# Attention heads in pairs on the tensor engine: row halves for the logits, column halves for the weighted values

### Which function is being tuned?

```python
HEAD_DIM = 64
# layer 0: heads 0-7 MLA (a head contracts over 64 + 32 here padded to 128 rows), heads 8-15 sliding window
s = einsum('bqhd,bkhd->bhqk', q, k) * scale     # + mask or relative bias
p = softmax(s, axis=-1)                          # sliding window: with one sink logit per head
o = einsum('bhqk,bkhd->bqhd', p, v)
# layer 1: heads 0-7 MoBA (with 256 positions: causal softmax + bias), heads 8-15 stick-breaking
z = einsum('bqhd,bkhd->bhqk', qc, k) * scale
log_1m = where(past, log_sigmoid(-z), 0.0)
after = cumsum(log_1m, reverse=True) - log_1m
w = where(past, exp(log_sigmoid(z) + after), 0.0)
o = einsum('bhqk,bkhd->bqhd', w, v)
h = h + concat(heads) @ w_out                    # then the experts: h = h + hier_moe(rms_norm(h))
```

### What does the change do?

TensorE works on pairs of heads. `logits` makes the first product of both heads and then the second product of both, so that products on rows 0 to 63 and on rows 64 to 127 follow each other in turn (the first eight heads of layer 0 use all rows). `turned_weights` does the transposes of both heads. `weighted` waits for the copies of both, then makes the first value product of both heads and the second of both, in turn on the two column halves of the array. In one turn TensorE issues the logits of pair i+1, then the transposes and the values of pair i-1. `sc`, `pr` and `nm` get four buffers for three, logits four PSUM banks for three, the outputs two for three. ScalarE copies the turned weights of head i-4 (before: i-2) after the exponential of head i, and VectorE copies the outputs of head i-6 (before: i-4).

```diff
--- before.py
+++ after.py
@@ -204,11 +204,11 @@
         v1 = sb("v1", [P, TT, 512])
         v2 = sb("v2", [P, TT, 512])
         bias = sb("bias", [P, HEADS, BLK])
-        sc = sb("sc", [P, 3, BLK])
-        pr = sb("pr", [P, 3, BLK])
+        sc = sb("sc", [P, 4, BLK])
+        pr = sb("pr", [P, 4, BLK])
         cs = sb("cs", [P, 2, BLK])
         pt = sb("pt", [P, 2, BLK])
-        nm = sb("nm", [P, 3, 10])
+        nm = sb("nm", [P, 4, 10])
         nsink = sb("nsink", [P, HEADS])
         st = sb("st", [P, 16])
         lg = sb("lg", [P, TT, GROUPS + EXPERTS])
@@ -282,10 +282,10 @@
                 for i in range(12):
                     B.plan(("in1", i), (4 + i) % 8)
             for n in range(2 * HEADS):
-                B.plan(("s", l, n), n % 3)
-                B.plan(("t", l, n), 3 + n % 2)
+                B.plan(("s", l, n), n % 4)
+                B.plan(("t", l, n), 4 + n % 2)
                 if n % 2 == 0:
-                    B.plan(("o", l, n // 2), 5 + (n // 2) % 3)
+                    B.plan(("o", l, n // 2), 6 + (n // 2) % 2)
             for i in range(4):
                 B.plan(("out", l, i), i)
             for b in range(4):
@@ -360,10 +360,7 @@
 
         def pv_done(eng, l, n):
 
-            if n % 2 == 0:
-                eng.wait_ge(sem("pv_even"), HEADS * l + n // 2 + 1)
-            else:
-                B.read(eng, ("o", l, n // 2))
+            B.read(eng, ("o", l, n // 2))
 
         def is_sb(l, n):
 
@@ -824,13 +821,13 @@
                     in1_reads(act, nc.scalar, 1)
 
 
-                for i in range(2 * HEADS + 2):
+                for i in range(2 * HEADS + 4):
                     if i < 2 * HEADS:
-                        j = i % 3
+                        j = i % 4
                         if not is_sb(l, i):
                             act.wait_ge(sem("max_ready"), 2 * HEADS * l + i + 1)
-                            if i >= 3:
-                                B.read(act, ("t", l, i - 3))
+                            if i >= 4:
+                                B.read(act, ("t", l, i - 4))
                             nc.scalar.activation(pr[:, j, 0:T], sc[:, j, 0:T], ACT.Exp, bias=nm[:, j, 0:1],
                                                  accum_out=nm[:, j, 2:3])
                             ins = nc.scalar.activation(pr[:, j, T:BLK], sc[:, j, T:BLK], ACT.Exp,
@@ -843,13 +840,13 @@
                         else:
 
                             B.taken(act, ("s", l, i))
-                            B.read(act, ("t", l, i - 3))
+                            B.read(act, ("t", l, i - 4))
                             nc.scalar.activation(pr[:, j, :], sc[:, j, :], ACT.Sigmoid, scale=-1.0)\
                               .then_inc(sem("left_ready"), 1)
                             nc.scalar.activation(sc[:, j, :], sc[:, j, :], ACT.Sigmoid)\
                               .then_inc(sem("share_ready"), 1)
-                    if i >= 2:
-                        n = i - 2
+                    if i >= 4:
+                        n = i - 4
                         src = B.read(act, ("t", l, n))
                         if n >= 2:
                             pv_done(act, l, n - 2)
@@ -975,12 +972,12 @@
                 else:
                     in1_reads(dve, V, 0)
 
-                for i in range(2 * HEADS + 6):
+                for i in range(2 * HEADS + 7):
                     if i < 2 * HEADS:
-                        j = i % 3
+                        j = i % 4
                         src = B.read(dve, ("s", l, i))
-                        if i >= 3 and not is_sb(l, i - 3):
-                            dve.wait_ge(sem("exp_ready"), 2 * HEADS * l + i - 2)
+                        if i >= 4 and not is_sb(l, i - 4):
+                            dve.wait_ge(sem("exp_ready"), 2 * HEADS * l + i - 3)
                         if l == 0 and i < HEADS:
                             scale, add = MLA_SCALE, c("causal")
                         elif l == 0:
@@ -1008,7 +1005,7 @@
                             ins.then_inc(sem("max_ready"), 1)
                     n = i - 1
                     if is_sb(l, n) and n < 2 * HEADS:
-                        j = n % 3
+                        j = n % 4
                         if n == HEADS:
                             step(dve, V.memset(after[:, BLK:BLK + 1], 1.0))
                         dve.wait_ge(sem("left_ready"), n - HEADS + 1)
@@ -1029,7 +1026,7 @@
                         V.tensor_scalar(pr[:, j, 0:T], pr[:, j, 0:T], nm[:, j, 6:7], None, ALU.mult)
                         V.tensor_scalar(pr[:, j, T:BLK], pr[:, j, T:BLK], nm[:, j, 7:8], None, ALU.mult)\
                          .then_inc(sem("p_ready"), 1)
-                    n = i - 4
+                    n = i - 6
                     if n >= 1 and n % 2 == 1 and n < 2 * HEADS:
                         src = B.read(dve, ("o", l, n // 2))
                         ins = V.tensor_copy(oT[:, n // 2, :], src[:, 0:T])
@@ -1223,46 +1220,56 @@
                         return v2[:, tt, HD * (n % 2):HD * (n % 2) + HD]
                     return (v1 if n < HEADS else v2)[:, tt, (n % HEADS) * HD:(n % HEADS + 1) * HD]
 
-                def logits(n):
-                    if l == 0 and n < HEADS and n % 2 == 0:
-                        B.taken(pe, ("mq", n // 2))
-                    if n == HEADS:
+                def logits(pair):
+                    if l == 0 and pair < HEADS // 2:
+                        B.taken(pe, ("mq", pair))
+                    if pair == HEADS // 2:
                         for key in ([("swq", 0), ("swq", 1), "swk", "swv"] if l == 0
                                     else [("in1", i) for i in range(6, 12)]):
                             B.taken(pe, key)
-                    q_, k_ = operands(n)
-                    o = B.begin(pe, ("s", l, n))
-                    mm(o[:, 0:T], q_[:, P:T], k_, True, True)
-                    B.written(mm(o[:, T:BLK], q_[:, 0:P], k_[:, 0:P], True, True), ("s", l, n))
-
-                logits(0)
-                for i in range(2 * HEADS + 3):
-                    if i + 1 < 2 * HEADS:
-                        logits(i + 1)
-                    n = i - 2
-                    if 0 <= n < 2 * HEADS:
+                    both = (2 * pair, 2 * pair + 1)
+                    outs = [B.begin(pe, ("s", l, n)) for n in both]
+                    for n, o in zip(both, outs):
+                        q_, k_ = operands(n)
+                        mm(o[:, 0:T], q_[:, P:T], k_, True, True)
+                    for n, o in zip(both, outs):
+                        q_, k_ = operands(n)
+                        B.written(mm(o[:, T:BLK], q_[:, 0:P], k_[:, 0:P], True, True), ("s", l, n))
+
+                def turned_weights(pair):
+                    for n in (2 * pair, 2 * pair + 1):
                         if is_sb(l, n):
                             pe.wait_ge(sem("sb_ready"), n - HEADS + 1)
                         else:
                             pe.wait_ge(sem("p_ready"), 2 * HEADS * l + n + 1)
-                        w = pr[:, n % 3, :]
+                        w = pr[:, n % 4, :]
                         o = B.begin(pe, ("t", l, n))
                         nc.tensor.transpose(o[:, 0:P], w[:, T:BLK], ident)
                         nc.tensor.transpose(o[:, P:2 * P], w[:, 0:P], ident)
                         ins = nc.tensor.transpose(o[:, 2 * P:3 * P], w[:, P:2 * P], ident)
                         B.written(ins, ("t", l, n))
-                    n = i - 3
-                    if n >= 0:
+
+                def weighted(pair):
+                    both = (2 * pair, 2 * pair + 1)
+                    o = B.begin(pe, ("o", l, pair))
+                    for n in both:
                         B.taken(pe, ("t", l, n))
+                    for n in both:
                         p0 = HD * (n % 2)
-                        o = B.begin(pe, ("o", l, n // 2)) if n % 2 == 0 else bank[B.at[("o", l, n // 2)][0]]
                         mm(o[p0:p0 + HD, 0:T], values(n, 0), pt[:, n % 2, 0:T], True, True)
+                    for n in both:
+                        p0 = HD * (n % 2)
                         ins = mm(o[p0:p0 + HD, P:T], values(n, 1), pt[:, n % 2, T:BLK], False, True,
                                  skip_group_check=True)
-                        if n % 2 == 0:
-                            ins.then_inc(sem("pv_even"), 1)
-                        else:
-                            B.written(ins, ("o", l, n // 2))
+                    B.written(ins, ("o", l, pair))
+
+                logits(0)
+                for i in range(HEADS + 1):
+                    if i + 1 < HEADS:
+                        logits(i + 1)
+                    if i >= 1:
+                        turned_weights(i - 1)
+                        weighted(i - 1)
 
                 for i in range(4):
                     tt, hf = i // 2, i % 2
```

### What does the profiler show before the change?

The page is one execution under the profiler, slowest core; times in us unless marked ns, Lnnn a source line. Parts: engine busy times, 40 slices in busy tenths (PEclk is TensorE's granted clock), DMA queues, the critical chain, the costliest instruction groups (busy, mean ns, idle before and its releaser), DMA issues.

```text
span 876.1 us, 10394 instructions
## 1 busy us (share of the span) xinstructions
PE 787.9 (90%) x4012; PEld 482.7 (55%) x4012; DVE 247.3 (28%) x743; ACT 163.2 (19%) x338; POOL 10.6 (1%) x11
## 2 busy tenths in 40 slices
PE   6970799699999999999799999997999999999995
PEld 5850564465455646545486846644654654655462
DVE  2320560522223223222300034513521322232133
ACT  2010560310110121111200034312112111101202
POOL 1000200000000000000000000000000000000000
PEclk9995799899999999999899995599999999999998
DMA  9996721439999999999825250205099999999951
GB/s 363 269 168 191 264 97 39 154 150 416 369 393 417 416 422 391 419 412 418 356 96 191 98 192 0 73 25 192 22 417 386 405 418 413 397 418 412 415 226 50
DMA packets 41679, 240.19 MB, mean 274 GB/s; under 512 B 4440, under 2 KB 4600, under 8 KB 23344
## 3 DMA queue, kind: packets, MB, share of 16 engines
q1 hardware_dynamic: 39152, 233.11, 65.9%
q0 software_dynamic: 2240, 6.30, 5.0%
q10 hardware_dynamic: 256, 0.37, 0.1%
HBM read 235.56 MB, written 4.19 MB: 274 GB/s over the span
## 4 chain that ended last, share of the span: by engine, by line
PE 81%; another core or an unknown queue 8%; DVE 3%; ACT 3%; issue 2%; POOL 1%; DMA 1%; DVEq 0%; ACTq 0%; POOLq 0%
PE bank L566 53%; PE bank L1088 24%; PE bank L1104 1%; ACT L401 1%; PE bank L1250 1%; DMA rw<-in_router 1%; DVE hT L548 1%; ACT sil L401 1%; PE bank L562 1%; DVE u L912 1%; PE bank L1251 1%; PE bank L1252 1%; POOL qk L758 1%; ACT u L786 0%
## 5 line engine op out<-in xcount | busy, mean ns | idle before, releaser
L566 PEld LDWEIGHTS bank<-v,u 128*128 128x128 f32 x512 | 124.2, 334 | 6.2 <-issue 3.3
L566 PE MATMUL bank<-v,u 128*128 128x128 f32 x512 | 122.9, 399 | 0.0
L566 PE MATMUL bank<-ring,hT 128*32 128x512 f32 x512 | 97.4, 647 | 16.4 <-DVE hT L548 16.4
L566 PE MATMUL bank<-ring,bias 128*32 128x512 f32 x896 | 107.7, 598 | 0.0
L399 ACT ACTIVATE bias<-bank 128x512 f32<-128x512 f32 x64 | 38.2, 597 | 327.7 <-PE bank L566 327.7
L1088 PE MATMUL bank<-uT,ring 128*128 128x256 f32 x400 | 87.5, 380 | 0.0
L566 PEld LDWEIGHTS bank<-con,bias 128*128 128x128 f32 x512 | 60.8, 191 | 40.2 <-issue 40.2
L1088 PEld LDWEIGHTS bank<-uT,ring 128*128 128x128 f32 x400 | 76.2, 191 | 11.0 <-issue 0.7
L566 PEld LDWEIGHTS bank<-ring,hT 128*32 128x32 f32 x512 | 24.5, 117 | 76.6 <-issue 67.8
L566 PE MATMUL bank<-con,bias 128*128 128x32 f32 x512 | 66.1, 278 | 0.0
L566 PE MATMUL bank<-bias,v 128*128 128x512 f32 x128 | 63.0, 615 | 0.2
(11 more groups left out here) (145 smaller groups left out, 589.9 us busy)
## 6 DMA issues: line engine op xcount, KB each, us to landing
ring<-in_down SPq DMA_DIRECT2D x64, 1024.0 KB, 10.4
ring<-in_gate SPq DMA_DIRECT2D x56, 1024.0 KB, 8.4
ring<-in_up SPq DMA_DIRECT2D x56, 1024.0 KB, 10.4
ring<-in_stream SPq DMA_DIRECT2D x12, 2048.0 KB, 13.2
qk<-in_gate SPq DMA_DIRECT2D x8, 1024.0 KB, 15.0
qk<-in_up SPq DMA_DIRECT2D x8, 1024.0 KB, 17.0
bias_rows<-rows POOLq DMA_DIRECT2D x2, 1536.0 KB, 64.1
ring<-in_stream SPq DMA_DIRECT2D x2, 1024.0 KB, 8.6
```

Of the source, the lines that this page charges most:

```text
L566: return nc.tensor.matmul(o, lhsT, rhs, start=start, stop=stop, **kw)
```

### What were the times without the change?

| | before |
|---|---|
| median of 3 runs | 873.46 us (873.02 to 874.53) |
| span of the profiled execution | 876.1 us |
| TensorE busy | 787.9 us (90%) |
| VectorE busy | 247.3 us (28%) |
| ScalarE busy | 163.2 us (19%) |
| chain that ended last, by engine | PE 81%, another core or an unknown queue 8%, DVE 3%, ACT 3% |
| first logits to first record of the output projection, layer 0 | 92.83 to 127.83 us |
| the same, layer 1 | 516.20 to 572.21 us |

### What happened to the run time?

The kernel now needs 2.9% more time.

| | before | after |
|---|---|---|
| median | 873.71 us (873.02 to 874.53, 4 runs) | 899.35 us (895.47 to 900.11, 4 runs) |
| ratio | | 1.0292, 95% interval 1.0261 to 1.0323: slower |
| profiled execution, its time | 874.53 us | 895.47 us |
| its span | 876.1 us | 893.7 us |
| its TensorE busy | 787.9 us (90%) | 765.3 us (86%) |

The kernel became 25.6 us slower by the medians. The profiled execution is the fastest of the four after the change: the span grew by 17.6 us from the one trace to the other, and what the other three executions lost more is in no trace.

What follows compares the result with a forecast made beforehand. TensorE set the pace before; the change was to make each pair one serial loop through TensorE, VectorE and ScalarE. Terms: 11 + 2 + 6 - 3 = 16 us slower, so 889 us, range 875 to 900 us.

Steps and rivals of the forecast that it cites:

- That the array can be shared: Sliding-window heads: two heads overlap on TensorE's array, seven records touching 0.15 us instead of two in 0.20 us.
- That the sharing saves little: Per pair of heads: at most one logits and one value product saved, about 0.8 us each at full clock.
- The loop, 6.0 us a pair at the upper clock: Layer 0 sliding-window pairs: logits 0.8, maximum 0.94, ScalarE 2 x 1.6, values 0.8, handovers 0.3; 6.0 us against 4.24 before.
- six loops: Layer 0's six sliding-window pairs, each a serial loop: a cost of 11 us.
- the unshared logits and the start: Layer 0: the first eight heads contract over all 128 rows and save no logits; with the start, 2 us more.
- The clock in layer 0, 6 us: TensorE idles about half of each loop, its clock falls for part of the stage: up to 10 us, 6 taken.
- Layer 1 gives back 3 us: Layer 1 heads at half clock: 7.2 us for a pair against 7.6, six loops give back 3 us.
- The sum, 16 us against 25.6: Whole kernel: 11 + 2 + 6 - 3 = 16 us slower, reaching the end since later work starts when attention ends.
- The way to the other side, 868 us, if the clock stayed up in both layers: Denser array keeps clock up: layer 1 gives back 12 us or more, layer 0 costs 8; 868 us; chance of faster 0.1.

### Why was the prediction right, and where its sum was not?

The prediction was slower, 889 us with a range of 875 to 900. The kernel took 899.35 us, within the range, at its upper end; one of its four executions took 900.11.

**Main cause.** The new order of work makes one closed loop per pair of heads. TensorE makes the values right after the transposes, so it waits for ScalarE's copies of the turned weights; each copy stands behind an exponential, and that needs the logits that TensorE has just made. TensorE waited 2.3 to 4.0 us for each of the first six pairs of layer 0, and a sliding-window pair went from 4.24 us to between 6.45 and 7.45. Shown by cutting it in two places: with both copies ahead of the exponentials the kernel took 855.14 us, and with the values made one pair later (with four buffers for the copies) 853.51 us, against 899.35. The rest of the change stayed in both, but for VectorE's copy of the outputs, which came two heads later in the second.

**What the loop costs, in two parts.** With five added products of TensorE in each of the first six waits of a layer the clock stayed up (0.96 and 1.00 in the heads of the two layers, 0.69 and 0.65 without), and the kernel took 875.22 us. So by the medians some 24 us (899.35 - 875.22) came by way of the clock, and some 20 (875.22 - 855.14) are the loop itself. By the profiled executions (895.47, 878.52 and 853.02 us) it is 17 and 25, so the split is known to some 7 us only; their sum, 42 to 44 us, is firmer. Against the kernel before this shows only as 25.6 us, because that kernel ran its layer 1 heads at clock 0.50 for most of the stage: with five added products in the one wait at the start of that stage it took 855.42 us and not 875.86. In round numbers: 20 + 24 - 20 = 24, against the 25.6 measured.

**That the array can be shared.** Predicted from logits of neighbouring heads that already overlapped. Right: the values of a pair, eight records, take 0.80 us at the upper clock, as four records of one head did before. The Trainium skill says the same, TensorE: Matmul & The Clock Gate, Part 3, "The mechanism": products on different groups of rows or columns of the array run at the same time. The trace agrees with its 0.80 us for the eight records.

**That the sharing saves little.** The prediction allowed at most 0.8 us for the logits of a pair and 0.8 for the values. With both copies ahead of the exponentials, TensorE's busy time in layer 0's heads did fall from 35.00 to 24.83 us, but the stage only from 35.00 to 33.75: the chain of waits then runs on VectorE, which needs 3.66 us for a pair of sliding-window heads, where TensorE needed 4.24 before. That next limit the prediction did not name. Open pairs (855.14 and 853.51 us) and single heads with the clock held up (855.42 us) are not told apart by their intervals, 0.9737 to 0.9829, 0.9709 to 0.982 and 0.9729 to 0.9808.

**The loop, 6.0 us a pair at the upper clock.** The prediction added up logits, maximum, ScalarE's work on two heads, values and handovers. Right: 6.05 us measured with the waits filled, and in the change itself the maximum took 0.94 us (120.03 to 120.97) and ScalarE's work on two heads 3.21 (120.97 to 124.18), forecast 0.94 and 3.2. VectorE's work on both heads runs beside ScalarE's and takes nearly as long, which the prediction did not see; it holds the second exponential up by 0.12 us. With the waits filled the heads of layer 0 took 47.29 us, 12.3 more than before; forecast were 11 for six loops and 2 for the unshared logits and the start.

**The clock in layer 0, 6 us.** Right: its mean fell from 0.92 to 0.69, and it cost 53.81 - 47.29 = 6.5 us.

**Layer 1 gives back 3 us.** 2.2 us measured, 56.01 to 53.83. The prediction's own figures, 7.6 us for two heads before and 7.2 for a pair, give 2.4 for six loops. It took the lower clock for both sides, and both ran at it for most of the stage. What the clock was worth there it did not price: 9.0 us in the closed loop (53.83 - 44.87), and 20.4 us in the kernel before (875.86 - 855.42).

**The sum, 16 us against 25.6.** In the heads it holds: 11 + 2 + 6 - 3 = 16 forecast, 18.8 - 2.2 = 16.6 in the two traces. What is missing lies outside, where the prediction had nothing. The spans of the traces differ by 17.6 us: the stretch from the first output projection to layer 1's heads became 1.8 us shorter (388.37 to 386.54) and all that follows layer 1's heads 3.0 us longer (303.89 to 306.88). The output projection behind each layer now begins at the lower clock and takes 29.36 and 29.34 us instead of 27.73, and this is part of it. The other 8 us are in no trace. The median after the change lies 3.9 us above the profiled execution, the median before 0.8 us below its own, and the times of the two profiled executions differ by 3.3 us more than their spans (20.9 and 17.6). Two of the three slower executions have mean clocks of 0.905 and 0.909 against 0.916, the third has 0.915; that they differ by the clock alone is not shown, and where the 8 us come from stays open.

**The way to the other side, 868 us, if the clock stayed up in both layers.** It was mispriced. With the clock held up by added products the closed loop took 875.22 us, no better than before. The prediction had layer 0 cost 8 us and layer 1 give back 12; measured were 12.3 and 11.1 (56.01 - 44.87).

### What carries over to other kernels?

When work of several engines is regrouped, write down for one turn what each engine waits for, in program order: if an engine waits within the turn for something that stands behind work which needs that engine's own newest result, all latencies of the loop add up, and no engine can work ahead of it. Keep one stage of other work between asking and waiting, or let the short copy that others wait for go ahead of the long operation that nobody waits for yet. And read the granted clock of each stage before crediting or blaming a change of order: here 20 us lay in a stage where TensorE was busy for 54.56 of 56.01 us, and five needless products recovered them.

### What did the runs show of the hardware?

- Two heads on different halves of the array need not alternate product by product: both products of one head and then both of the other took 1.55 us for the eight value records at the lower clock and 0.88 at the upper, in turn 1.55 and 0.87.
- A stage can sit at the lower clock with TensorE busy all the time. Before the change layer 1's heads had TensorE busy for 54.56 of 56.01 us at a mean clock of 0.57, and after a single wait of 1.27 us near its start it stayed at 0.50 from 522.0 to 569.5 us, 47 us long. With 2.3 us of full-array products in that place the mean clock of the stage was 1.00, and the stage took 35.43 us. The Trainium skill puts it, in TensorE: Matmul & The Clock Gate, "What's actually happening", as "the default state is throttled, and activity releases the throttle"; this trace agrees in that added activity kept the upper level, and adds that the engine's busy share did not tell the two levels apart.
- With both copies ahead of the exponentials TensorE waited 0.67 to 2.07 us between the transposes and the values of a pair, and the mean clock was 1.00 in layer 1 and 0.92 in layer 0, which starts low. In the change it waited 2.3 to 4.5 us in that place for the first six pairs of each layer, and the clock was 0.65 and 0.69. The length of one wait alone does not tell what the clock does: in layer 1 it held 1.00 across a wait of 2.07 us with the copies first, and fell to 0.50 behind one of 1.27 us in the kernel before.
- When TensorE shares its array between two heads, another engine can become the limit at once: its busy time in layer 0's heads fell by 10.2 us (35.00 to 24.83), the stage by 1.25 us, and VectorE's 3.66 us a pair set the pace of the sliding-window heads.
